# The attention third of an output projection is projected before its norm is known, and normalised on VectorE when the banks are read

## The diff under test

Tiles 8 to 11 of the mix are no longer normalised before they are split: their hi part is a scaled copy of the raw attention output (times its gain) on ScalarE, their lo part a fused multiply and subtract on VectorE. An output tile now uses two banks, one for the SSD tiles and one for the attention tiles. VectorE reads them: it multiplies the attention bank by the inverse root, adds the other bank, and writes the output tile, where ScalarE copied one bank before; ScalarE squares the written tile. The first three half tiles of weights are split inside the attention loop (ScalarE hi, VectorE lo), where GpSimd made the lo parts of the first four after it; VectorE makes the lo parts of all 16. The squares of the attention channels begin as soon as a pair of heads is complete, and the projection's first three products stand before the last unit's values.

```diff
-    ... or U_BACK + BACK[1] + 1 <= u < U_FFN + BACK[1]        # lo_on_vector
+    ... or U_BACK <= u < U_FFN + BACK[1]
@@ TensorE
+            def out_part(n, first, end):
+                for k in range(first, end):
+                    half, kk = divmod(k, OUT_TILES)
+                    u = UNIT["out", 2 * n + half]
+                    bank = banks[n % 3] if k < KD else banks[3 + n % 3]
+                    if k == 0:
+                        if n == 0:
+                            pe.wait_ge(S["job_read"], N_ATT)
+                            pe.wait_ge(S["inverses"], 2)
+                        elif n >= 3:
+                            pe.wait_ge(S["out_read"], n - 2)
+                    if kk == 0:
+                        pe.wait_ge(*lo_made(u))
+                    if n == 0:
+                        pe.wait_ge(S["mix_lo"], k + 1)
+                    m = three(bank[:, 0:W], unit_hi(u, kk * P, P), unit_lo(u, kk * P, P), at_r(MIX_HI + k * W, W), at_r(MIX_LO + k * W, W),
+                              k in (0, KD), k in (KD - 1, 11))
...
-            out_part(0, 0, 4)
+                if st == UNITS_A + 1:
+                    out_part(0, 0, 3)
+            out_part(0, 3, KD)
             group_sum(2)
-            out_part(0, 4, KD)
             out_part(1, 0, OUT_TILES)
-            for n in range(NX):
-                out_part(n, (KD, OUT_TILES)[n] if n < 2 else 0, 12)
+            out_part(0, KD, 12)
+            for n in range(1, NX):
+                out_part(n, OUT_TILES if n == 1 else 0, 12)
@@ ScalarE
+                else:
+                    act.wait_ge(S["o_out"], UNITS_A)
+                    activate(at_r(MIX_HI + k * W, W), at(ATT + (k - KD) * W, W), ACT.Copy, scale=col("attn", k - KD)).then_inc(S["mix_hi"], 1)
...
                 if st in (10, 11, 12, 13):
                     square(st - 6)
+                    if st > 10:
+                        split_to(U_BACK + st - 10)
...
                 if st in (UNITS_A, UNITS_A + 1):
-                    for k in range(4):
-                        mix_first(4 * (st - UNITS_A) + k)
-                if st == 18:
-                    split_to(U_BACK + BACK[1])
-            for i in range(KD, 12):
-                square(i)
+                    square(KD + st - UNITS_A)
+                    for k in range(2):
+                        mix_first(2 * (st - UNITS_A) + k)
+            square(KD + 2)
+            mix_first(4)
+            square(KD + 3)
+            for k in range(5, 12):
+                mix_first(k)
+            split_to(U_BACK + 4)
             group_root(2)
...
-                copy(at(OUTT + n * W, W), turning(job)[:, 0:W])
...
-                activate(at(SQ2 + n * W, W), turning(job)[:, 0:W], ACT.Square).then_inc(S["out_squared"], 1)
...
+                act.wait_ge(S["out_read"], n + 1)
+                activate(at(SQ2 + n * W, W), at(OUTT + n * W, W), ACT.Square).then_inc(S["out_squared"], 1)
@@ VectorE
+                    stt(at_r(MIX_LO + k * W, W), at(ATT + (k - KD) * W, W), col("attn", k - KD), hi, ALU.mult, ALU.subtract).then_inc(S["mix_lo"], 1)
...
+                if st in (12, 13, 14):
+                    lo_of(U_BACK + st - 12)
             for k in range(KD):
                 mix_whole(k)
                 if k >= 2:
                     mix_rest(k - 2)
-            mix_rest(6)
-            mix_rest(7)
+            for k in range(6, 12):
+                mix_rest(k)
+            lo_of(U_BACK + 3)
             group_inverse(2)
-            for k in range(KD, 12):
-                mix_whole(k)
-                if k > KD:
-                    mix_rest(k - 1)
-            mix_rest(11)
...
+            def out_whole(n):
+                dve.wait_ge(S["roots"], 3)
+                dve.wait_ge(S["job_done"], JOB["out", n, 0] + 1)
+                out = at(OUTT + n * W, W)
+                chained(tt(out, banks[3 + n % 3][:, 0:W], at(RR + 2 * W, W), ALU.mult))
+                tt(out, out, banks[n % 3][:, 0:W], ALU.add).then_inc(S["out_read"], 1)
...
+            for n in range(NX):
+                out_whole(n)
+                if n >= 2:
+                    square_added(n - 1)
+                if n < NX - 1:
+                    lo_of(U_BACK + 2 * n + 4)
+                    lo_of(U_BACK + 2 * n + 5)
@@ GpSimd
-            for u in range(U_BACK, U_BACK + BACK[1] + 1):
-                lo_of(u)
```

More of the change, by code:

```diff
@@ L108, in lo_on_vector @@
     kind, i, _ = UNITS[u]
-    return kind == "down" or (kind, i) in (("conv", 2), ("conv", X0 + 4), ("z", 2), ("z", 4), ("z", 6)) or U_BACK + BACK[1] + 1 <= u < U_FFN + BACK[1]
+    return kind == "down" or (kind, i) in (("conv", 2), ("conv", X0 + 4), ("z", 2), ("z", 4), ("z", 6)) or U_BACK <= u < U_FFN + BACK[1]
 JOBS = [("conv", t, p) for p in range(3) for t in range(2)]
@@ L290, in encoder @@
             z_tanh z_ready u_ready u_squared group_added sums_done inverses roots mix_full mix_hi mix_lo
-            bias_added q_ready s_done s_biased p_exp p_scaled pt_done pt_out o_done o_out
+            bias_added q_ready s_done s_biased p_exp p_scaled pt_done pt_out o_done o_out out_read
             out_squared out_sq_added out_sum out_root x_res out_scaled x1_ready x1_squared x1_sq_added x1_sum x1_root h2_hi h2_lo x1_turned x1_out
@@ L802, in group_sum @@
                 m.then_inc(S["sums_done"], 1)
+            def out_part(n, first, end):
[15 more added lines that the diff above has]
+                              k in (0, KD), k in (KD - 1, 11))
+                    if kk == OUT_TILES - 1:
+                        m.then_inc(S["job_done" if half else "weights_used"], 1)
             for st in range(UNITS_A + 3):
@@ L812, in _ @@
                     group_sum(st // 15)
[L815 to L830, removed]
-            out_part(0, 0, 4)
+                if st == UNITS_A + 1:
+                    out_part(0, 0, 3)
+            out_part(0, 3, KD)
             group_sum(2)
-            out_part(0, 4, KD)
             out_part(1, 0, OUT_TILES)
-            for n in range(NX):
-                out_part(n, (KD, OUT_TILES)[n] if n < 2 else 0, 12)
+            out_part(0, KD, 12)
+            for n in range(1, NX):
+                out_part(n, OUT_TILES if n == 1 else 0, 12)
             pe.wait_ge(S["out_sq_added"], 1)
-            mm(banks[3][:, 0:W], ones, at(SQ2, W), start=True, stop=False)
+            mm(banks[6][:, 0:W], ones, at(SQ2, W), start=True, stop=False)
             pe.wait_ge(S["out_squared"], NX)
-            mm(banks[3][:, 0:W], ones, at(SQ2 + (NX - 1) * W, W), start=False, stop=True).then_inc(S["out_sum"], 1)
+            mm(banks[6][:, 0:W], ones, at(SQ2 + (NX - 1) * W, W), start=False, stop=True).then_inc(S["out_sum"], 1)
             def first_residual():
@@ L1145, in square @@
                     act.wait_ge(S["u_ready"], i + 1)
-                elif i == KD:
-                    act.wait_ge(S["o_out"], UNITS_A)
+                else:
+                    act.wait_ge(S["o_out"], UNITS_A - PAIRS + i - KD + 1)
                 if i >= 4:
@@ L1157, in mix_first @@
             def mix_first(k):
[L1158 to L1161, removed]
+                if k < KD:
+                    act.wait_ge(S["mix_full"], k + 1)
+                    copy(at_r(MIX_HI + k * W, W), at(YT + k * W, W)).then_inc(S["mix_hi"], 1)
+                else:
+                    act.wait_ge(S["o_out"], UNITS_A)
+                    activate(at_r(MIX_HI + k * W, W), at(ATT + (k - KD) * W, W), ACT.Copy, scale=col("attn", k - KD)).then_inc(S["mix_hi"], 1)
             for st in range(UNITS_A + 3):
@@ L1173, in _ @@
                     square(st - 6)
+                    if st > 10:
+                        split_to(U_BACK + st - 10)
                 if st == UNITS_A - 1:
+                    act.wait_ge(*weights_used(U_Z_END - 1))
                     group_root(0)
@@ L1178, in _ @@
                 if st in (UNITS_A, UNITS_A + 1):
-                    for k in range(4):
-                        mix_first(4 * (st - UNITS_A) + k)
-                if st == 18:
-                    split_to(U_BACK + BACK[1])
-            for i in range(KD, 12):
-                square(i)
+                    square(KD + st - UNITS_A)
[7 more added lines that the diff above has]
+            split_to(U_BACK + 4)
             group_root(2)
-            split_to(U_BACK + BACK[1] + 1)
-            for k in range(KD, 12):
-                mix_first(k)
             for n in range(NX):
                 job = JOB["out", n, 0]
-                split_to(UNIT["out", 2 * n] + BACK[1] + 1)
+                if n:
+                    split_to(UNIT["out", 2 * n] + BACK[1] + 1)
                 act.wait_ge(S["job_done"], job + 1)
@@ L1195, in _ @@
                     split_to(UNIT["out", 2 * n] + BACK[1] + 2)
-                copy(at(OUTT + n * W, W), turning(job)[:, 0:W])
-                if n == 0:
-                    act.wait_ge(S["mix_full"], 12)
-                activate(at(SQ2 + n * W, W), turning(job)[:, 0:W], ACT.Square).then_inc(S["out_squared"], 1)
```

(38 more changed lines are left out.)

## The computation

```python
attn = rms_norm(attn, attn_out_norm)          # norm over the 512 attention channels of a token
ssd  = ssd_mixer(...)                         # ends in rms_norm over two groups of 512 channels
mix  = jnp.concatenate([attn, ssd], axis=-1) @ w_out       # 1536 -> 1024
x    = x + rms_norm(mix, norm_mix_post)
h    = rms_norm(x, norm_ffn_pre)
gate = depthwise_conv(h @ w_gate, ffn_conv_w, ffn_conv_b)
f    = (gelu(gate) * (h @ w_up)) @ w_down
return x + rms_norm(f, norm_ffn_post)

def rms_norm(x, g):
    return x * rsqrt(mean(x * x, axis=-1) + EPS) * g
```

## The kernel as it stood

| what | value |
|---|---|
| timed runs | 681.2, 698.44, 714.64 us (median 698.44) |
| the profiled execution: its time | 681.98 us |
| the profiled execution: its span, slowest core | 680.2 us |
| spans of the eight cores | 674.2 to 680.2 us |
| mean granted TensorE clock of the cores | 0.950 to 0.958 |
| TensorE busy | 602.3 us, 89% |
| VectorE busy | 508.9 us, 75% |
| ScalarE busy | 289.0 us, 42% |
| GpSimd busy | 244.2 us, 36% |

### Profiler output for the unedited kernel

How to read it: one execution, slowest core, us unless ns; L and a number is a source line. 1 busy time by engine, 2 the same in 40 slices (tenths; PEclk the granted TensorE clock), 3 DMA queues, 4 the chain that set the end, 5 groups by cost and what they waited for, 6 DMA issues and landing times.

```text
span 680.2 us, 10268 instructions; the slowest of 8 cores (674.2 to 680.2 us)
## 1 busy us (share of the span) xinstructions
PE 602.3 (89%) x3982; PEld 551.2 (81%) x3982; DVE 508.9 (75%) x807; ACT 289.0 (42%) x509; POOL 244.2 (36%) x138
## 2 busy tenths in 40 slices
PE   1489899899997999999888986895989999999994
PEld 0279788799996999999876765894889999999993
DVE  0895866658769687687966666658898888888885
ACT  4533335343244142343436464555534444444433
POOL 2541232421421214214245323104255555555551
PEclk9988989899999899999997886897899999999998
DMA  8500111411112211121315203462455556565641
GB/s 227 187 32 0 63 63 28 141 63 43 41 53 72 75 52 37 55 71 39 123 37 161 77 26 133 122 208 66 146 166 179 177 177 182 182 175 177 180 151 63
DMA packets 29024, 72.24 MB, mean 106 GB/s; under 512 B 2544, under 2 KB 13616, under 8 KB 28976
## 3 DMA queue, kind: packets, MB, share of 16 engines
q1 hardware_dynamic: 25868, 69.45, 33.5%
q10 hardware_dynamic: 3108, 2.13, 1.1%
HBM read 70.49 MB, written 1.08 MB: 105 GB/s over the span
## 4 chain that ended last, share of the span: by engine, by line
PE 62%; DVE 22%; ACT 5%; DMA 4%; issue 4%; POOL 2%; SPq 1%; DVEq 0%; ACTq 0%; POOLq 0%
PE bank L512 15%; PE bank L514 14%; PE bank L513 14%; PE bank L897 2%; DVE working L1285 2%; PE bank L898 2%; PE bank L899 2%; DMA weights<-w_proj 2%; DVE inputs L1272 2%; DVE normalised_rounded L1260 2%; DMA inputs<-x 2%; PE bank L665 1%; ACT normalised_rounded L942 1%; PE bank L689 1%; PE bank L779 1%
## 5 line engine op out<-in xcount | busy, mean ns | idle before, releaser
L512 PE MATMUL bank<-normalised_rounded,weights_rounded 128*128 128x344 f32 (+4 forms) x480 | 158.6, 330 | 12.9 <-POOL weights_rounded L1688 5.4
L514 PE MATMUL bank<-normalised_rounded,weights_rounded 128*128 128x344 f32 (+4 forms) x480 | 154.8, 323 | 0.0
L513 PE MATMUL bank<-normalised_rounded,weights_rounded 128*128 128x344 f32 (+4 forms) x480 | 154.7, 322 | 0.0
L1688 POOL TENSOR_TENSOR normalised_rounded<-normalised,normalised_rounded 128x1024 fp32r<-128x1024 f32 (+1 forms) x45 | 106.8, 2375 | 107.9 <-ACT normalised_rounded L942 107.9
L1688 POOL TENSOR_TENSOR weights_rounded<-weights,weights_rounded 128x1024 fp32r<-128x1024 f32 x27 | 67.8, 2511 | 126.4 <-ACT weights_rounded L942 126.4
L512 PEld LDWEIGHTS bank<-normalised_rounded,weights_rounded 128*128 128x128 f32 x480 | 92.9, 194 | 17.8 <-issue 6.2
L512 PE MATMUL bank<-inputs_rounded,normalised_rounded 128*128 128x258 f32 (+1 forms) x336 | 97.1, 289 | 1.7 <-POOL normalised_rounded L1688 1.7
L942 ACT CAST normalised_rounded<-normalised 128x1024 fp32r<-128x1024 f32 (+1 forms) x82 | 81.8, 1002 | 38.9 <-PE bank L514 38.1
L513 PEld LDWEIGHTS bank<-normalised_rounded,weights_rounded 128*128 128x128 f32 x480 | 93.1, 194 | 2.8
L514 PEld LDWEIGHTS bank<-normalised_rounded,weights_rounded 128*128 128x128 f32 x480 | 93.0, 194 | 2.7
L514 PE MATMUL bank<-inputs_rounded,normalised_rounded 128*128 128x258 f32 (+1 forms) x336 | 94.5, 281 | 0.0
(11 more groups left out here) (228 smaller groups left out, 1185.3 us busy)
## 6 DMA issues: line engine op xcount, KB each, us to landing
normalised<-w_gu SPq DMA_DIRECT2D x44, 512.0 KB, 4.5
weights<-w_proj SPq DMA_DIRECT2D x32, 512.0 KB, 3.6
normalised<-w_down_rows SPq DMA_DIRECT2D x22, 512.0 KB, 3.3
normalised<-w_out_tiles SPq DMA_DIRECT2D x16, 384.0 KB, 3.9
inputs<-x SPq DMA_DIRECT2D x6, 688.0 KB, 12.3
working<-sums_by_head ACTq DMA_DIRECT2D x6, 346.7 KB
working<-bias SPq DMA_DIRECT2D x8, 192.0 KB
working<-bias SPq DMA_DIRECT2D x8, 144.0 KB
```

The source lines that it names most:

```text
L512: mm(out, hi_w, hi, start=first, stop=False)
L513: mm(out, hi_w, lo, start=False, stop=False)
L514: return mm(out, lo_w, hi, start=False, stop=last)
L1688: tt(unit_lo(u), unit_raw(u), unit_hi(u).bitcast(F), ALU.subtract).then_inc(S["lo_pool"], 1)
```

## A guess before measuring

TensorE, once its operands are there, was taken as the limit: 34.4 us of projection matmuls. 8.5 us gained, against 0.4 us on the tail and 2 us for splits, net about 6 us: from 681 to 682 us to 676 us, range 667 to 691.

## On the chip

The edit saved 0.97% of the run time.

The changed kernel takes 676.22 us (median of six runs, 674.91 to 678.12). Against the kernel before the ratio is 0.9903, with a 95% interval of 0.9888 to 0.9918: it is faster by 1.0%, some 6.6 us, on a kernel before whose counted runs beside it took 681.2 to 683.76 us. Runs in which one die took over 1% longer than the other at a lower granted TensorE clock are left out of every ratio and mean here, and in profiles only cores without such a clock are read.

The account below looks back on a forecast made before the run.

Parts of the forecast that it names:

- 8.5 us were forecast: End of the output projection: its last product comes near 451.5 us where it ran to 460 us, 8.5 us gained.
- GpSimd subtractions that overlapped with stretched VectorE work: Between last attention units and projection's end: the change takes these subtractions out of the path; no separate size given.
- Some 6 us still lost: Output projection: some 6 us beyond its 34.4 us of matmuls stay lost to mix-split feeding, the sum and slow starting clock.
- I count 2 us: Attention loop: three weight splits add 5.4 us of ScalarE and VectorE work, 2 us counted since both had gaps.
- Some 0.4 us on the tail: Tail behind the projection: evicting with two VectorE passes before the square adds some 0.4 us.
- VectorE keeps up: Projection, per output tile: VectorE needs about 3.2 us against 4.3 us of TensorE, so it should keep up.
- the strongest rival: Loop and projection: splits cost 5.4 us in full, TensorE waits about a microsecond per output tile; near 687 us, no own chance.

## Afterwards

### Why the prediction was right, and where its steps were not

The prediction was 676 us with a range of 667 to 691, "within 2%" at 0.83; measured were 676.22 us and a ratio of 0.9903. The net gain was sized well (about 6 us forecast, some 6.6 measured), but its terms were not: at the last product 8.5 us were forecast and 7.8 measured, for the splits in the attention loop 2 us of loss and none measured, for the tail 0.4 and 1.1. They partly cancelled, so that the number came so close is in part luck.

**The main cause.** The attention norm was taken off the path to the projection's last third; the moved weight splits come second. This shows when the change is built up in steps, on a clock that starts on each core with the square-root table load at the end of the attention loop. The first matmul behind the projection and its norm comes 61.41 us later in the kernel before; 60.81 with the order of squares and products alone; 57.64 with the deferred norm as well; 54.69 with the weight splits moved too, which is the whole change. So the order is worth 0.6 us, the deferral 3.2 us net, the weight splits up to 2.95 us. The mean span of all cores agrees on the first two steps (677.1, 676.3, 672.5 us) and gives the third only 1.5 us (670.9); the time of the slowest core shows the deferral (ratio to the kernel before 0.9981 ahead of it, 0.9898 with it) and doesn't resolve the third step at all (0.9898 without it, 0.9903 with it, intervals of some 0.002 to either side). Whole spans also hold what no edit touched: the time at which the scores of the first edge unit begin differs between the profiles by 3 us (medians of the cores, 366.8 to 370.0 us).

**How the deferral works.** At the last product it saves 4.3 us (54.56 to 50.28), of which the eviction gives back 1.1 us. About half is the wait for the root: when the changed kernel's tiles 8 to 11 were made to wait for it again, and nothing else was changed, TensorE paused 1.7 us and ended 2.55 us later. The other half the prediction did not name: with that wait in place, the weight splits behind the loop and the eviction on VectorE, dropping the four full-width passes (0.48 us each) still moves the last product from 54.56 to 52.36 us. Those passes alternate with ScalarE's copies and VectorE's subtractions, so tiles arrived 0.74 us apart where TensorE needs 0.36 us for one, and the clock granted to TensorE behind them fell to 0.50. That kernel and the one with the order alone differ in the eviction too, which no run parts from the passes; TensorE's rows show no wait for it. The scaled copy and the fused subtraction do the gain's multiplication in the same passes, and the norm's multiplication moved to where VectorE had time.

**"GpSimd subtractions that overlapped with stretched VectorE work": right, but not all that the moved splits took away.** A 258-column VectorE pass took 0.47 us alone and 2.03 to 2.09 us beside GpSimd's 768-column subtraction (1.9 us each). In the kernel before this lay on the path to the sum of the attention squares: ScalarE waited 3.21 us for a stretched pass, and the squares stood behind it.

```profile
414.40 2.05 DVE L1557 SCALAR_TENSOR_TENSOR working<-working 128x258 f32<-128x258 f32 x1
...
416.49 0.41 ACT L1161 CAST normalised_rounded<-working 128x258 fp32r<-128x258 f32 x1 [3.21 <-DVE working L1557]
```

The Trainium skill (SBUF — State Buffer, "Who interferes with whom") says that a VectorE instruction with two inputs in SBUF contends with a GpSimd instruction that reads SBUF, and that the port pair the two share is an exclusive lock. The trace agrees: with the weight splits put back behind the loop, both stretched passes ended 0.29 us behind the end of the subtraction beside them. In that run the first product came 2.5 us later for another reason, which the prediction did not count: it waited 2.72 us for GpSimd's lo part of its own weights.

**"Some 6 us still lost": this term was mis-sized.** The forecast had the first product near 411 us and the last near 451.5, so 40.5 us for 34.4 us of matmuls. Counted from the kernel before's table load (404.62 us) they came at 408.9 and 452.0 us: an earlier start and 43.1 us, of which 8.7 lost. The step that failed is to take an earlier first product for earlier work done. Three products had been put ahead of the last attention unit's values, and so held back the values (ScalarE waited 2.54 us for them), with them the squares and the split of the attention tiles. With those three products moved behind the values, the first product came 2.2 us later, the last 2.65 us earlier, and the kernel's ratio to the kernel before was 0.9860 (0.9837 to 0.9882). The sum of the squares then began 2.0 us earlier and the clock granted to TensorE rose earlier; how much of the 2.65 us each is worth, no run tells. The 0.6 us of the order alone hold a loss of the same kind: in that kernel the sum began 15.7 us after the table load, in the kernel before 14.2.

**"I count 2 us" for the three splits in the attention loop: no cost shows.** From the first edge unit's scores to the table load the median of the cores is 33.0 us before and after (single cores 31.9 to 34.7). ScalarE and VectorE had the gaps: right behind the first two splits, ScalarE still waited 0.77 and 0.83 us for TensorE, VectorE 3.26 and 0.83 us.

**"Some 0.4 us on the tail": it was 1.1 us**, 1.78 to 2.88 us from last product to root. The forecast counted the two eviction passes before the square, not what queued behind them on VectorE: the running sum of squares, for which the first half of the norm's sum on TensorE now waits 1.43 us.

**VectorE keeps up: right.** In steady state evictions follow each other at 4.34 us (their additions start at 435.66 and 440.00 us), the pace of 36 matmuls at 0.12 us, and the trace has no wait of TensorE in that stretch. So the strongest rival, in which the splits lie on the loop's chain in full and VectorE makes TensorE wait about a microsecond per output tile, ending near 687 us, had neither of its conditions.

Not followed: behind that first matmul of the feed-forward part the kernels differ by up to 1.2 us (213.1 to 214.3 us to the end, medians of the cores). The two kernels whose attention tiles wait for the root are the shortest, at 213.1 us; no experiment says why.

### What to carry to other kernels

A per-token factor that is known late can be moved behind a linear projection if the eviction has room for one more pass; what it buys is not only the wait for the factor but the full-width passes that alternated between engines before the split, which here were worth about as much. An earlier first instruction is no gain in itself: before work is slipped into a gap, look at who waits for what stands behind it in the same queue. When parts are worth a third of a per cent each, the slowest core's time won't separate them; marks counted from a common event, over all cores, do.

### What the hardware showed that was not expected

The same pause can cost clock on one core and not on another. With both parts of the change put back, TensorE paused 1.67 us before tile 8 on core 2 and 1.66 us on core 7. In the 2 us stretches behind the pause (PEclk is the third column from the end) core 2, whose pause ended at 424.9 us, was granted about half clock:

```profile
426.04:428.04 2.00, 2.00 (x13) 2.00 (x12) 1.05 (x4) 0.97 (x2) 0.00 (x0) 0.60 0.00 0
428.04:430.04 2.00, 2.00 (x12) 2.00 (x12) 1.73 (x2) 1.00 (x2) 0.00 (x0) 0.54 0.00 0
```

Core 7, whose pause ended at 426.8 us, kept full clock:

```profile
427.12:429.12 2.00, 2.00 (x18) 2.00 (x17) 1.22 (x4) 0.69 (x2) 0.00 (x0) 1.00 0.00 0
429.12:431.12 2.00, 2.00 (x18) 1.96 (x18) 1.70 (x4) 1.82 (x4) 0.00 (x0) 1.00 0.00 0
```

That is 25 matmuls against 36 in 4 us, near 1.2 and at 2.4 GHz. Core 2 started tile 8 0.8 us earlier than core 7 (21.87 and 22.67 us after the table load) and ended the projection 0.6 us later (53.13 and 52.52): the clock cost it 1.4 us. Ahead of the pause core 2 had been granted 0.74 during the sum of squares (418.04 to 421.04 us), core 7 only 0.50 in the matching stretch (419.12 to 422.12 us).
